# Prompt logits of a hybrid decoder layer from split keys in the rounded float32 format

## The diff under test

The high part of the keys (rounded by ScalarE) goes to a buffer in which it stands on both halves of the partitions: `kA` for even heads, `kB` and `kB_own` for odd ones. ScalarE writes the head's own half, and a transfer from SBUF to SBUF copies it to the other. VectorE puts the rounded query on the head's half of `q2`, and what rounding left on the other half. It subtracts the high keys from `kT` in place (`kL`). A head's logits are then the rounded query over `kL` on 64 partitions, and `q2` over the high keys on 128, all F32R. The new step is `kpart`, one per head: head 0 after unit `mv 0 1`, head 1 after `mv 0 3`, head i + 2 in the slot of head i's logits. The output of the keys is stored earlier (`kout`, after `fv 0 4`), since `kT` is overwritten. For room, split pieces have two raw buffers instead of three, two of four split buffers are narrower, and the eleventh buffer of the late ring lies over `kA`.

```diff
-NR, NW = 3, 4
-NL = NR + 2 * NW
+NR, NW = 2, 4
+NL = NR + 2 * NW + 1
...
+    put(("fv", 0, 4), ("kout", 0))
+    put(("mv", 0, 1), ("kpart", 0))
+    put(("mv", 0, 3), ("kpart", 1))
+    for n in range(0, len(stages) - 6, 3):
+        put(slots[n + (7 if n >= 13 else 6)], ("kpart", n // 3 + 2))
...
+        kA_base = top[0]
+        raw.append(take("raw_last", [P, D]))
+        kA = at("kA", kA_base, [P, SEQ], F32R)
+        q2 = take("q2", [P, 2, P], F32R)
...
+                elif kind == "kout":
+                    sp.wait_ge(kn_done, 2 * WC + 1)
+                    sp.dma_start(o["kT"], kT[:, :, PW:]).then_inc(kT_out, 16)
+                elif kind == "kpart":
+
+                    sp.wait_ge(kh_done, i + 1)
+                    at_0, at_1 = (slice(j * DH, (j + 1) * DH) for j in (i % 2, 1 - i % 2))
+                    if i % 2 == 0:
+                        sp.dma_start(kA[at_1].bitcast(F32), kA[at_0].bitcast(F32)).then_inc(kA_in, 16)
+                    else:
+                        sp.dma_start(kB[at_1].bitcast(F32), kB[at_0].bitcast(F32)).then_inc(kB_in, 16)
+                        sp.dma_start(kB_own[at_1, i // 2, 0:P].bitcast(F32), kB_own[at_0, i // 2, 0:P].bitcast(F32)).then_inc(kB_in, 16)
...
+                elif kind == "kpart":
+                    at_0 = slice(i % 2 * DH, (i % 2 + 1) * DH)
+                    act.wait_ge(kn_done, 2 * WC + 1)
+                    act.wait_ge(gturn_mm, 1)
+                    act.wait_ge(q2_done, i + 1)
+                    if i > 1:
+                        act.wait_ge(lg_mm, i - 1)
+                    if i % 2 == 0:
+                        nc.scalar.copy(kA[at_0], kT[at_0, i // 2, 0:SEQ]).then_inc(kh_done, 1)
+                    else:
+                        nc.scalar.copy(kB_own[at_0, i // 2, 0:P], kT[at_0, i // 2, PW:SEQ])
+                        own.step(nc.scalar.copy(kB[at_0], kT[at_0, i // 2, 0:PW]))
+                        nc.scalar.copy(unread[:, 1:2], epsc[:]).then_inc(kh_done, 1)
...
+                elif kind == "kpart":
+                    at_0, at_1 = (slice(j * DH, (j + 1) * DH) for j in (i % 2, 1 - i % 2))
+                    c, q = i // 2, i % 2
+                    if i > 1:
+                        dve.wait_ge(lg_mm, i - 1)
+                    own.step(nc.vector.tensor_copy(q2[at_0, q], zq[at_0, c, 0:P]))
+                    nc.vector.tensor_tensor(q2[at_1, q], zq[at_0, c, 0:P], q2[at_0, q].bitcast(F32), ALU.subtract).then_inc(q2_done, 1)
+                    dve.wait_ge(kh_done, i + 1)
+                    dve.wait_ge(kT_out, 16)
+                    if q == 0:
+                        nc.vector.tensor_tensor(kL[at_0, c, 0:SEQ], kT[at_0, c, 0:SEQ], kA[at_0].bitcast(F32), ALU.subtract).then_inc(kl_done, 1)
+                    else:
+                        own.step(nc.vector.tensor_tensor(kL[at_0, c, PW:SEQ], kT[at_0, c, PW:SEQ], kB_own[at_0, c, 0:P].bitcast(F32), ALU.subtract))
+                        nc.vector.tensor_tensor(kL[at_0, c, 0:PW], kT[at_0, c, 0:PW], kB[at_0].bitcast(F32), ALU.subtract).then_inc(kl_done, 1)
...
+                    pe.wait_ge(kl_done, i + 1)
+                    if i % 2 == 0:
+                        pe.wait_ge(kA_in, 16 * (i // 2 + 1))
+                    else:
+                        pe.wait_ge(kB_in, 32 * (i // 2 + 1))
                     rows = slice(i % 2 * DH, (i % 2 + 1) * DH)
-                    q = zq[rows, i // 2, 0:P]
-                    nc.tensor.matmul(L0[:], q, kT[rows, i // 2, 0:512], start=True, stop=True)
-                    nc.tensor.matmul(L1[:], q, kT[rows, i // 2, 512:SEQ], start=True, stop=False)
+                    c, both = i // 2, q2[:, i % 2]
+                    nc.tensor.matmul(L0[:], q2[rows, i % 2], kL[rows, c, 0:512], start=True, stop=False)
+                    nc.tensor.matmul(L1[:], q2[rows, i % 2], kL[rows, c, 512:SEQ], start=True, stop=False)
+                    if i % 2 == 0:
+                        nc.tensor.matmul(L0[:], both, kA[:, 0:512], start=False, stop=True)
+                        nc.tensor.matmul(L1[:], both, kA[:, 512:], start=False, stop=False)
+                    else:
+                        nc.tensor.matmul(L0[:], both, kB[:, 0:512], start=False, stop=True)
+                        nc.tensor.matmul(L1[:, 0:PW - 512], both, kB[:, 512:], start=False, stop=False)
+                        nc.tensor.matmul(L1[:, PW - 512:], both, kB_own[:, c, 0:P], start=False, stop=False)
                     nc.tensor.matmul(L1[:, 512 - P:], identb[:], maskb[:], start=False, stop=True).then_inc(lg_mm, 1)
```

More of the change, by code:

```diff
@@ L325, in program @@
         raw = [take(f"raw{i}", [P, PIECE]) for i in range(NR)]
[L326 to L329, removed]
+        split_at, wh, wl = {}, [], []
+        for i in range(NW):
+            for part, to in (("wh", wh), ("wl", wl)):
+                split_at[part, i] = top[0]
+                to.append(take(f"{part}{i}", [P, PIECE if i < 2 else D], F32R))
+        raw += [at(f"raw{NR + n}", split_at[part, i], [P, PIECE if i < 2 else D])
+                for n, (part, i) in enumerate((part, i) for first in (0, 2) for part in ("wh", "wl") for i in (first, first + 1))]
+        kA_base = top[0]
+        raw.append(take("raw_last", [P, D]))
+        kA = at("kA", kA_base, [P, SEQ], F32R)
+        q2 = take("q2", [P, 2, P], F32R)
         x_dec = take("x_dec", [P, KC, SW], F32R)
@@ L332, in program @@
         rB = take("rB", [P, TW])
+        kB = at("kB", rB_base, [P, PW], F32R)
         gt = at("gt", rB_base, [P, NB, GW])
@@ L335, in program @@
         assert (NB + 1) * GW <= PW
+        kB_own = at("kB_own", top[0], [P, WC, TO], F32R)
         zq = take("zq", [P, WC + HM, TO])
@@ L377, in program @@
         kT = take("kT", [P, WC, TW])
+        kL = at("kL", k_base, [P, WC, TW], F32R)
         k_end = top[0]
@@ L482, in program @@
         ksq, kn_mm, kn_r, kn_done = sem("ksq"), sem("kn_mm"), sem("kn_r"), sem("kn_done")
+        kT_out, kh_done, kA_in, kB_in, kl_done, q2_done = (sem(n) for n in ("kT_out", "kh_done", "kA_in", "kB_in", "kl_done", "q2_done"))
         nF_in, lg_mm, nb_done, exp_done, turn_mm, pt_done, val_mm, y_done = (
@@ L618, in _ @@
                     if i == 0:
-                        sp.wait_ge(kn_done, 2 * WC + 1)
-                        store(o["kT"], kT[:, :, PW:])
                         out_wait(sp, "fvs", 1)
@@ L650, in _ @@
                     store(o["outT"][:, c - 1:c + 1, :], yout[:, c - 1:c + 1, :])
+            sp.wait_ge(kT_out, 16)
             sp.wait_ge(stored, 16 * stores[0])
```

## The computation

```python
def fox_prompt(q, k, v, lf):                 # q, k: (1, 1024, 8 heads, 64)
    f_cum = jnp.cumsum(lf, axis=1)
    f_keys = f_cum.transpose(0, 2, 1)
    def block(args):                         # one block of 128 queries: one core
        qb, fb, start = args
        logits = jnp.einsum('bthd,bshd->bhts', qb, k).astype(jnp.float32) * F_SCALE
        logits = logits + fb.transpose(0, 2, 1)[..., None] - f_keys[:, :, None, :]
        qpos = start + jnp.arange(Q_BLOCK)
        logits = jnp.where(kpos[None, :] <= qpos[:, None], logits, -jnp.inf)
        p = jax.nn.softmax(logits, axis=-1)
        return jnp.einsum('bhts,bshd->bthd', p.astype(v.dtype), v)
```

## The kernel as it stood

| | |
|---|---|
| median of 3 runs | 513.81 us (511.73 to 526.35) |
| profiled execution | 510.65 us, span of its slowest core 508.8 us |
| TensorE busy | 499.3 us, 98% of the span |
| VectorE, ScalarE, GpSimd busy | 191.4, 106.4, 72.8 us |
| granted TensorE clock, mean of each core | 0.996 to 1.000 |
| share of the chain that ended last | PE 95%, DMA 2%, DVE 1%, ACT 1% |
| matmuls of two-part units, x384 for each of three products | 110.4, 108.3, 108.3 us busy |
| HBM read | 84.23 MB, 169 GB/s over the span |

### Its profile

One profiled execution on the slowest core, in us unless ns is written; L12 is line 12 of the kernel. 1 busy time (PEld: TensorE's weight loads), 2 busy tenths in 40 slices (PEclk: granted clock), 3 DMA queues, 4 the chain that ended last, 5 costly groups with the idle time before them and its releaser, 6 DMA issues.

```text
span 508.8 us, 9290 instructions; the slowest of 8 cores (505.4 to 508.8 us)
## 1 busy us (share of the span) xinstructions
PE 499.3 (98%) x3992; PEld 475.9 (94%) x3992; DVE 191.4 (38%) x420; ACT 106.4 (21%) x159; POOL 72.8 (14%) x101
## 2 busy tenths in 40 slices
PE   6999899999999999999999999999999999999997
PEld 6999789999998888998889987999999999999997
DVE  2995325555873533423334252335121111110004
ACT  4834424312102112111110111300320000010012
POOL 3971001010100100100002400000411111111210
PEclk8999999999999999999999999999999999999999
DMA  7964502002034210311502999556999899998931
GB/s 209 321 212 135 169 2 81 3 5 80 0 100 114 84 41 36 131 43 43 206 1 76 269 336 362 184 195 192 279 331 325 293 291 298 288 294 290 301 133 44
DMA packets 26440, 86.48 MB, mean 170 GB/s; under 512 B 4480, under 2 KB 5644, under 8 KB 26400
## 3 DMA queue, kind: packets, MB, share of 16 engines
q1 hardware_dynamic: 25824, 83.78, 51.1%
q0 software_dynamic: 576, 2.11, 1.3%
HBM read 84.23 MB, written 1.65 MB: 169 GB/s over the span
## 4 chain that ended last, share of the span: by engine, by line
PE 95%; DMA 2%; DVE 1%; ACT 1%; issue 0%; SPq 0%; DVEq 0%; ACTq 0%
PE unit_bank L1235 41%; PE unit_bank L1279 27%; PE unit_bank L1248 6%; PE small_bank L1398 3%; PE unit_bank L1287 2%; PE logit_pair L1377 2%; PE logit_pair L1248 2%; DMA xraw<-in_xT 1%; PE turn_pair L1385 1%; PE logit_pair L1367 1%; PE logit_pair L1378 1%; PE small_bank L1408 1%; DMA raw<-in_w_fg 1%; PE turn_pair L1434 1%; PE turn_pair L1248 1%; PE logit_pair L1235 1%
## 5 line engine op out<-in xcount | busy, mean ns | idle before, releaser
L1279 PE MATMUL unit_bank<-wh,xh 128*128 128x256 f32 (+1 forms) x384 | 110.4, 288 | 0.0
L1279 PE MATMUL unit_bank<-wh,xl 128*128 128x256 f32 (+1 forms) x384 | 108.3, 282 | 0.0
L1279 PE MATMUL unit_bank<-wl,xh 128*128 128x256 f32 (+1 forms) x384 | 108.3, 282 | 0.0
L1235 PE MATMUL unit_bank<-x5g,raw 128*128 128x132 f32 x832 | 94.1, 276 | 0.0
L1235 PEld LDWEIGHTS unit_bank<-x5g,raw 128*128 128x128 f32 x832 | 93.8, 190 | 0.0
L1279 PEld LDWEIGHTS unit_bank<-wh,xh 128*128 128x128 f32 x384 | 72.4, 189 | 0.1
L1279 PEld LDWEIGHTS unit_bank<-wl,xh 128*128 128x128 f32 x384 | 72.3, 188 | 0.0
L1279 PEld LDWEIGHTS unit_bank<-wh,xl 128*128 128x128 f32 x384 | 72.2, 188 | 0.0
L1235 PEld LDWEIGHTS unit_bank<-xg,raw 128*128 128x128 f32 x320 | 37.8, 190 | 4.9 <-issue 2.9
L1235 PE MATMUL unit_bank<-xg,raw 128*128 128x132 f32 x320 | 41.4, 282 | 0.1
L1235 PE MATMUL unit_bank<-hid,raw 128*128 128x132 f32 x352 | 39.8, 276 | 0.0
(11 more groups left out here) (309 smaller groups left out, 675.7 us busy)
## 6 DMA issues: line engine op xcount, KB each, us to landing
raw<-in_stream SPq DMA_DIRECT2D x126, 512.0 KB, 5.4
xraw<-in_xT SPq DMA_DIRECT2D x8, 514.0 KB, 11.8
oraw<-in_stream SPq DMA_DIRECT2D x8, 512.0 KB, 7.4
nF<-scratch_fb SPq DMA_DIRECT2D x8, 512.0 KB, 3.8
raw<-in_w_fg SPq DMA_DIRECT2D x2, 544.0 KB, 6.7
mB<-scratch_mrows SPq DMA_DIRECT2D x1, 792.0 KB, 6.1
xg<-in_x_own SPq DMA_DIRECT2D x1, 528.0 KB, 3.4
xres<-in_x_own SPq DMA_DIRECT2D x1, 528.0 KB, 16.1
```

The lines of the kernel that those rows point to most:

```text
L1235: ins = nc.tensor.matmul(bank(n)[:, 0:TO], whole(p)[:, first:first + P], x[:, k], start=k == 0, stop=k == len(tiles) - 1)
L1279: ins = nc.tensor.matmul(bank(n)[:, 0:w], s, m[:, cols], start=k == 0 and j == 0, stop=k == KC - 1 and j == 2)
```

## On the chip

Slower: a run takes 1.1% more time than it did.

| | before | after |
|---|---|---|
| undisturbed runs | 511.73 and 513.81 us, and 510.65 us in the profiled execution | 516.61 (profiled), 517.79 and 518.45 us |
| ratio after to before | | 1.0113, 95% interval 1.0079 to 1.0147 |
| span of the slowest core, profiled execution | 508.8 us (core 1) | 514.8 us (core 5) |
| granted clock, mean of each core | 0.996 to 1.000 | 0.985 to 0.995 |
| TensorE / VectorE / ScalarE busy | 499.3 / 191.4 / 106.4 us | 498.2 / 203.5 / 114.8 us |

Of five runs each, those in which the cores of one die or more had a much lower mean clock (526 to 530 us, both kernels) are left out of the table and the ratio. The kernel is slower by 1.1%.

The account below looks back on a forecast made before the run. The prediction took TensorE, without idle time where the change acts, as the bound. From 513.8 us it took 7.6 and added 2, giving 508.2 us, set slightly lower at 507.5 us for the faster profiled execution; range 503.0 to 512.0.

Parts of the forecast that it names:

- the cost side of the sum: What the change adds on TensorE: one standstill of about 2 us before the column transposes, all other added work hidden.
- The saving, the other side: Time taken off TensorE by the new logits: 0.95 us less per head, 7.6 us for eight.
- What the logits save: One head's logits on TensorE go from 2.07 us to 1.12 us, with matmuls of 512 columns estimated at 0.24 us.
- The wait at the transposes: The first key part delays VectorE's bias row, so TensorE stands still about 2 us once, before the column transposes.
- Two raw buffers instead of three: Losing one raw buffer for split pieces should not matter, since a split pair is read for about 25 us.
- From the third head on this has some 30 us to hide in: From the third head on, VectorE's and ScalarE's key work and the copies between partitions have some 30 us to hide in.
- the way to the other side: Strongest counter-case: key parts' waits on VectorE hold up evacuations, some 1.5 us per head beyond the first stall.
- the 517 us of that scenario: Counter-case total: held-up evacuations and a late stream one buffer short give back all the gain and more, about 517 us.
- The late weight stream: Counter-case's other half: the late weight stream starts with one buffer fewer ready; no separate size given.

## Review

### Why the prediction was wrong

The prediction was 507.5 us within 503 to 512, from a saving of 7.6 us and one wait of 2 us. Measured were 516.6 to 518.5 us, 1.13% slower than before (interval 0.79% to 1.47%). The step that failed is the cost side of the sum: it had one wait of 2 us and nothing for the loss of a raw buffer, for what stands behind a later key part on VectorE, and for the clock. On the slowest core that side measured 11.8 us. The saving, the other side, was too large by 2.2 us.

**The main cause of the measured outcome** is that TensorE, which had stood still hardly anywhere, got three longer or new waits, and that behind them its granted clock fell. On the slowest core, core 5, the logits gave back 5.4 us. The waits took about 1.8 us at the first key norm (3.5 us, where the slowest core before had 1.7), 2.0 us at the column transposes and 2.3 us at the first state product, 6.1 us in all. The lower clock took another 2.7 us after the first and 3.0 us after the second: that is what core 5 needs more than core 1 of the same program for the same instructions (26.7 against 24.0 us from the first norm matmul to the first value unit, 9.4 against 6.4 us from the transposes to the first logits). That is 11.8 us against 5.4 us; the spans of the slowest cores differ by 6.0 us, with the token matmuls beginning 1.3 us sooner and the late stream 0.6 us longer. With the waits at the transposes and at the state product taken away by moving three key parts in the order of work, the kernel took 512.82 us (ratio 0.9993); with a third raw buffer at the start as well, 508.76 us (ratio 0.9924), with the same logits.

The kernel before is not free of such falls of the clock, though its profiled execution shows none behind its start: in 28 of its runs 53 of 224 cores had a mean clock of 0.993 or less and spans of 510.6 us in the mean, against 506.8 us where it was 0.999 or more. In the three runs of the changed kernel between 516.6 and 518.5 us it was 18 of 24 cores.

**What the logits save** was mis-sized. The prediction said 1.12 us per head instead of 2.07, 7.6 us in all; the rows show 1.39 us, 5.4 us in all. A matmul of 512 columns in the rounded format does take 0.23 us. But the first one on 64 partitions, and the first on 128 partitions behind it, take 0.43 us each, and the mask takes 0.07 us instead of 0.16. The kernel before showed the same step once: of its two plain float32 matmuls, two records each, the first took 1.05 us and the second 0.86 us, and the prediction left that 0.2 us out of its new sum.

**The wait at the transposes** was foreseen in place, cause and size: the prediction said about 2 us, the trace says 2.0 us, with VectorE held for 2.95 us by the first key part. What was missed is what it sets off. The clock in the stretch from 150 to 160 us was 0.74 on core 5, and the 48 matmuls of 256 columns behind the wait took 8.57 us instead of 5.86 us on core 1, whose clock stayed at 1.00. Such a wait of 2 us cost 5 us on the slowest core. Six of eight cores paid for it in clock, four of them 1.5 to 1.7 us and two 3.0 to 3.1 us. The prediction put this term at nothing.

**Two raw buffers instead of three** was a step that failed outright. The prediction said this should not matter, since a split pair is read for 25 us. That may hold in the steady part, where TensorE did not wait for a split piece, and not at the start. There, from 35 to 56 us, TensorE runs the query units, which read no split pair, and four pieces are split in that time. The second value piece had waited for the low part of the third key piece, and now waits for that of the fourth, 1.7 us later (its transfer starts at 51.72 us and not at 49.98 us with that edit alone); ScalarE stands in its program before that piece, and the squares of the first keys stand behind it. The kernel before with two raw buffers and nothing else took 515.24 us, ratio 1.0043 (1.0016 to 1.0069), with the wait at the norm 3.8 us instead of 1.7 us.

**"From the third head on this has some 30 us to hide in"** was true of the result and not of the engine. No logits of the changed kernel waited for their keys. But the key part of the sixth head (head 5, counted from 0) stands ahead of the evacuation of the decode row `mks 0` in VectorE's program, and the state product behind it needs that evacuation. VectorE's timeline, slowest core of the changed kernel:

```profile
206.67 0.15 DVE L1180 TENSOR_SCALAR nb<-mx 128x1 f32<-128x1 f32 x1
206.85 0.22 DVE L1162 CAST q<-zq 64x128 fp32r<-64x128 f32 x1
207.11 0.29 DVE L1163 TENSOR_TENSOR q<-zq,q 64x128 fp32r<-64x128 f32 x1
209.43 0.29 DVE L1169 TENSOR_TENSOR kL<-kT,kB_own 64x128 fp32r<-64x128 f32 x1 [2.03 <-ACT unread L853]
209.75 1.09 DVE L1170 TENSOR_TENSOR kL<-kT,kB 64x896 fp32r<-64x896 f32 x1
...
211.76 1.42 DVE L1075 TENSOR_SCALAR mk_s<-low_s,rcol_s 4x256 f32<-4x256 f32 x1
```

Two microseconds of this are VectorE waiting for ScalarE, which first had to do the exponentials of the head before. A further 1.1 us is the evacuation itself, 1.42 us and not 0.34 us as in the kernel before, beside a subtraction on GpSimd. The wait was 2.3 us on all eight cores, and with this one key part two units later it was gone and the stretch 2.4 us shorter. The prediction named such waits as the way to the other side, but as 1.5 us for every head; TensorE paid for them at one head only, where it wanted the held evacuation. So the 517 us of that scenario lies near the measured time by luck.

**The late weight stream**, the other half of that scenario, took no part: 226.6 us against 226.0 us. With two raw buffers and the eleventh late buffer alone, and the logits as they were, it is 226.0 to 226.1 us on all cores, so the buffers are not the cause of the 0.6 us; what is was not traced.

### What to carry to other kernels

When one engine has no idle time, price a change by the order of the other engines' programs and not by their idle share: ask of each new step what stands behind it there and when TensorE wants that. Count the start separately when a ring loses a buffer, since the argument from the steady part says nothing of it. And price a new wait of about 2 us on TensorE at more than its length: on a kernel of eight cores, where the slowest counts, the granted clock that may fall behind it cost 1.5 to 3 us more here, on six of eight cores.

### What the runs showed of the hardware that was not expected

- A wait of only 2.0 us, with matmuls in an unbroken run on both sides, was followed by a lower granted clock on six of eight cores, and not on the other two in the same execution. Those two, cores 1 and 6, had their fall some 55 us later, behind the wait of 2.3 us at the state product (0.91 from 200 to 220 us), and core 7 fell at both. At the first key norm waits of 0.3 to 2.1 us (the kernel before, and the changed one with a third raw buffer at the start and three key parts later) were followed by no fall on any core, those of 2.9 to 3.5 us in the changed kernel by one on five of eight. So the length of the wait alone does not say what follows.
- Where a head's logits go from matmuls on 128 partitions to 64 and back, the first matmul took about 0.2 us more each time (0.43 against 0.23 us for 512 columns). The other query operand comes in at the same places, and no run here separates the two.
- The evacuation of `mk_s`, 4x256 elements, took 1.42 us while GpSimd's subtraction ran (210.42 to 213.04 us), and 0.34 us in the kernel before, where it ran alone. The Trainium skill (SBUF — State Buffer, section "Who interferes with whom") says VectorE and GpSimd share a pair of ports that one instruction holds while the other waits; the trace agrees, since the operation ended 0.1 us after that subtraction. So a delayed operation of VectorE did not just move, it grew by 1.1 us.
- A copy of 256 KB from SBUF to SBUF took 3.2 us in the median, but 4.86 and 5.12 us for the first head in two kernels that make its key part later, where it was issued 1.5 us behind a 512 KB load of bias rows. Nothing else about these two was varied, so the load as the reason is argued and not shown.
